# Opening of a two-layer trunk in another order, with part of the first layer's weight tiles cast a second time and written one stage later

## The chip, the cores and the metric

The kernel runs on all 8 cores of one Trainium2 chip. Each core works on its own share and no core waits for another. The time is device microseconds (us) of the slowest core, from one launch; smaller is better. A core has five instruction queues that matter here: PE (TensorE, matrix products), DVE (VectorE), ACT (ScalarE), POOL (GpSimd) and SP (SyncE, which only issues transfers). POOL issues transfers too, among its arithmetic. The transfers of both run on the core's 16 DMA engines.

## The reference

The reference is one inference step of a trunk of two layers, d_model 1024, for 16 prompts of 2048 tokens and 8 samples of 32 tokens; a core has two prompts and one sample. Cut to what matters:

```python
def trunk_layer(x, lp, pos0, past):
    h = rmsnorm(x, lp['g_mix'])
    z = h @ lp['w_in']                                  # (B, T, 2048)
    q, k, v, c_b, c_c, c_h, g_u, g_v, p_in = jnp.split(z, split_points(), axis=-1)
    q, k = partial_rope(q), partial_rope(k)
    o_attn = window_attention(q, k, v, sink)            # 64-token chunks, each sees itself and two before
    o_conv = c_b * causal_dwconv(c_c * c_h, conv_w)     # width 3
    o_gmlp = gelu(g_u) * (w_s @ layernorm(gelu(g_v)) + b_s)   # inside 128-token chunks
    o_pool = (trailing_means(p_in) - p_in) @ pool_w * pool_scale   # windows 2, 4, 8, 16
    x = x + concat([o_attn, o_conv, o_gmlp, o_pool]) @ lp['w_out']
    up = causal_dwconv(rmsnorm(x, lp['g_ffn']) @ lp['w_up'], ffn_conv_w)   # 2 x 2816 columns
    gate, val = jnp.split(up, 2, axis=-1)
    return x + (silu(gate) * val) @ lp['w_down']
```

After two layers follows a last RMSNorm. The caches and states (keys and values, last rows of each convolution and of the pooling) are outputs too. Weights and activations come as f32.

## The kernel before

**Stages.** A core's 4096 prompt tokens are cut into 8 units of 512 tokens. A list of 16 items (unit, layer) says in which order they are worked on: two units of layer 0, the same two of layer 1, then the next two units. Stage 0 is the *opening*: the mixer (everything up to `w_out`) of item 0, together with the 32-token sample part of layer 0. Stage s, from 1 to 16, runs the feed-forward part of item s-1 in 22 slots for the up projection (`slot_up`) and 16 for the down projection (`slot_down`), and threads the mixer of item s between them, so that PE has FFN products to do while the other engines finish a step of the mixer. The opening has no FFN beside it: there PE can only do what the mixer has ready.

**Order.** Each engine has a class with the same methods (`proj_q`, `scores`, `out`, ...), and each engine's program calls `opening`, `slot_up` and `slot_down` and does its own share of each step. So the order of the calls in these three functions is the order of the work on every engine, and semaphores join the engines.

**Names.** `main` is the 512-token part, `samp` the sample. `proj_q`, `proj_k`, `conv_h/c/b`, `proj_u`, `value`, `pool_in` are projections of the normalised input `hnM` (PE); `exps`, `softmax`, `turn`, `attend`, `back` are the steps of attention for one of four 128-row blocks of queries (S0 to S3 below are the `scores` of the four): scores `psb<-kT,qab` on PE, maximum and sums on DVE, exponentials on ACT, transposition of `Pn` to `PT` by PE and ACT, products with `vtm` on PE, division on DVE (`On`), transposition back into `mixT`. `pool_mean` makes the trailing means (`pooled`, DVE) and `pool_out` multiplies them on PE; `gate` and `gated` are the spatial gating; `value_rs` and `value_ln` its layer norm (`lnr`, `gv`, `lnbb`). `out(c)` is output block c of `w_out` and the residual sum. PSUM has 8 banks (`psb`); `bank()` gives a step the bank of a list (`mixer`, or `BANKS["s"]` for scores) that was given away longest ago, and the step waits until that bank's last reader is done.

**Weights.** They lie in tiles: per layer 12 mixer tiles (`wm`, tiles 8 to 11 hold `w_out`), 22 up tiles (`wu`) and 16 down tiles (`wd`), the first two kinds 512 KB each in bf16. At the first use of a layer (items 0 and 2, `cast(i)`) POOL issues a transfer that reads f32 and writes bf16 into SBUF, and SP writes the tile back to DRAM as a bf16 image (`im_m`, `im_u`, `im_d`); every later use is a plain load of the image by SP. A buffer is free for its next tile when PE has used it and, where it was written back, when the store has landed.

```python
def cast(i):
    return i in (0, 2)

def f_put(self, s, t):              # in slot t the tile two slots ahead is stored
    n = (s - 1) * NFT + t + STORE
    if n >= 4 and n < NST * NFT:
        self.f_store(1 + n // NFT, n % NFT)
```

Of the kernel before, what the change touches and what calls it, by code (L numbers as in the profile page):

```python
# [25 lines left out]
NUT = NJ  # L26
NDT = 16
NFT = NUT + NDT
NST = 16
# [13 lines left out]
SWAPM = [i + 8 if i < 8 else (i - 8 if i < 16 else i) for i in range(32)]  # L43
KORDER = [2, 3, 4, 5, 6, 7, 0, 1]
# [183 lines left out]

def early(p):
    return p.x == 0 and p.i >= 2 and p.i != 4  # L230
# [10 lines left out]
class Engine:  # L241
# [9 lines left out]
    norm_acc = proj_q = proj_k = conv_h = conv_c = conv_b = proj_u = gelu_u = value = value_rs = value_ln = constant = offset = gate = gated = pool_in = pool_mean = pool_out = piece  # L251
# [28 lines left out]
    def opening(self, mp):  # L280
# [11 lines left out]
        self.proj_q(main, 0)  # L292
        self.proj_q(main, 1)
        self.proj_k(main)
# [3 lines left out]
        self.norm_rs(samp, "M")  # L298
        self.conv(main, 0)
        self.conv_h(main, 1)  # L300
        self.scores(main, 0)
        self.exps(main, 0)
        self.conv_c(main, 1)
        self.conv_b(main, 1)
        for k in range(8):
            self.norm_hn(samp, "M", k)
# [4 lines left out]
        for tb in range(4):  # L311
            self.value(main, tb)
        self.scores(main, 1)
        self.exps(main, 1)
        self.proj_q(samp, 0)
# [3 lines left out]
        self.softmax(main, 0)  # L319
        self.turn(main, 0)  # L320
# [3 lines left out]
        self.value_rs(main)  # L324
        self.pool_in(main, 0)
        self.attend(main, 0)
        self.scores(main, 2)
        self.exps(main, 2)
        self.pool_in(main, 1)
        self.constant(main)  # L330
        self.softmax(main, 1)
        self.turn(main, 1)
        self.value_ln(main, 0)
        self.value_ln(main, 1)
        self.attend(main, 1)
        self.back(main, 0)
        self.scores(main, 3)
        self.exps(main, 3)
        self.softmax(main, 2)
        self.turn(main, 2)  # L340
        self.value_ln(main, 2)
        self.value_ln(main, 3)
        self.pool_mean(main, 0)
        self.attend(main, 2)
        self.back(main, 1)
        self.softmax(main, 3)
        self.turn(main, 3)
        self.pool_out(main, 0)
        self.pool_mean(main, 1)
# [5 lines left out]
        self.attend(main, 3)  # L355
        self.back(main, 2)
        self.pool_out(main, 1)
        self.gate(main, 0)
        self.gate(main, 1)
        self.gated(main, 0)  # L360
        self.back(main, 3)
        self.gated(main, 1)
        self.history(main)
        self.opening_stores()
        self.value(samp, 0)
        self.pool_in(samp, 0)
        self.pool_in(samp, 1)
        self.out(main, 0)
# [6 lines left out]
        self.value_rs(samp)  # L375
        self.pool_mean(samp, 0)
        self.pool_mean(samp, 1)
        self.out(main, 2)
        self.value_ln(samp, 0)
# [14 lines left out]
        for c in range(4):  # L394
            self.out(samp, c)
        self.norm_sum(main, "F", 0)
        self.norm_rs(main, "F")
        for c in range(4, 8):
            self.out(samp, c)
        self.norm_hn_all(main, "F")  # L400
        for p in mp:
            self.halo(p)
# [4 lines left out]
        self.norm_hn_all(samp, "F")  # L407
        for k in range(3):
            self.m_load(1, k)
# [142 lines left out]
    def slot_down(self, s, d, mp, fp):  # L552
# [141 lines left out]
        if d == 13:  # L694
            self.m_store(s, 11)
# [50 lines left out]
class TensorE(Engine):  # L746
# [37 lines left out]
    def opening(self, mp):  # L784
        self.mixer = [0, 1, 2, 3]
        super().opening(mp)
# [5 lines left out]
    def norm_sum(self, p, kind, k):  # L792
        e, s = self.e, self.s
        if k == 0:
            self.bank("s" if kind == "F" and p.i == 0 and p.sm else "nf" if kind == "F" and not p.sm or p.id == (0, 1) else "m", ("norm", kind) + p.id, s.dve_norm.at(kind, *p.id, 7))
# [20 lines left out]

    def proj_q(self, p, X):
        self.proj(p, "Q%d" % X, X, self.s.dve_mix.at("Q%d" % X, "shuf", *p.id), split=X == 0)

    def proj_k(self, p):  # L820
        self.proj(p, "K", 2, self.s.dve_mix.at("K", "shuf", *p.id))
# [799 lines left out]
class GpSimd(Engine):  # L1621
# [101 lines left out]
    def m_load(self, i, k):  # L1723
        if cast(i) and i:
            self.m_cast(i, k)
# [631 lines left out]
```

## Time and profile before

| | |
|---|---|
| median of 3 runs | 2862.84 us (2860.45, 2862.84, 2872.89) |
| the profiled execution | 2859.81 us |
| its span on the slowest core (core 5) | 2858.0 us |
| spans of the 8 cores | 2848.2 to 2858.0 us |
| granted TensorE clock, mean of each core | 0.985 to 0.987 |
| PE busy | 2699.4 us, 94% of the span |
| DVE, ACT, POOL busy | 67%, 54%, 54% |
| stage 0 (the opening) | 0 to 113.6 us |
| stage 1 | 113.6 to 310.3 us |
| stage 2 | 310.3 to about 507 us |

The profile is one execution on the slowest core; its instructions carry start, duration and what ended the idle time ahead of them. 2859.81 us is the time of that execution as the runs measure it, 1.81 us more than the span from its first to its last instruction. Stages 3 to 16 have the same program in both kernels except for where loads find their images.

### The profile page before, as it was taken

The page shows a single profiled execution, that of the slowest core. Times are in us where ns is not written, and L with a number is a line of the kernel's source. Part 1 is how long each engine was busy: PE and PEld are TensorE (multiplying, and loading weights), DVE is VectorE, ACT ScalarE, POOL GpSimd, SP SyncE. Part 2 cuts the span into 40 slices and gives each one's busy share as a digit, 9 for nine tenths or more (in the row PEclk, how much of TensorE's full clock was granted, in tenths as well). Part 3 has the DMA queues.
Part 4 walks back from the last instruction along what each step waited for, and adds up shares of the span by engine and source line. Part 5 has one row for each costly group of instructions (what it writes and reads, how often), then busy time and mean ns, then how long its engine had stood idle before and what let it go on. Part 6 is the DMA issues. An engine that isn't in the chain of part 4 may idle for free.

```text
span 2858.0 us, 55963 instructions; the slowest of 8 cores (2848.2 to 2858.0 us)
## 1 busy us (share of the span) xinstructions
PE 2699.4 (94%) x14898; PEld 1259.7 (44%) x14898; DVE 1901.7 (67%) x4121; ACT 1533.1 (54%) x3233; POOL 1531.4 (54%) x1656
## 2 busy tenths in 40 slices
PE   6799998889999999999999999999999999999997
PEld 2344444444344444444444444444444444444443
DVE  5675575665866758476675947667594875758573
ACT  3565544644655545455555546555555655545462
POOL 3474654654646546464655646454565645546463
PEclk9899999999999999999999999999999999999999
DMA  9998756997636544443654644354464645454353
GB/s 184 257 206 182 219 136 149 212 203 201 201 127 202 167 149 145 133 158 123 198 171 148 202 132 161 128 168 141 148 202 131 192 129 161 141 153 144 112 184 119
DMA packets 159790, 472.98 MB, mean 165 GB/s; under 512 B 21758, under 2 KB 23424, under 8 KB 159488
## 3 DMA queue, kind: packets, MB, share of 16 engines
q1 hardware_dynamic: 144048, 421.66, 45.9%
q0 software_dynamic: 15440, 47.75, 11.0%
q8 instruction: 133, 2.18, 0.3%
q14 instruction: 169, 1.38, 0.2%
HBM read 451.96 MB, written 65.12 MB: 181 GB/s over the span
## 4 chain that ended last, share of the span: by engine, by line
PE 73%; DVE 11%; issue 7%; ACT 4%; DMA 2%; POOL 2%; DVEq 0%; ACTq 0%; POOLq 0%; SPq 0%
PE psb L1005 29%; PE psb L1053 18%; PE psb L814 10%; PE psb L983 8%; PE psb L851 3%; DVE cc L1600 1%; DVE cc L1596 1%; ACT cc L1066 1%; PE psb L1027 1%; PE psb L1028 1%; ACT L1066 1%; DMA wsM<-im_m 1%; DMA wsF<-wu 1%; DVE ast L1531 1%; PE psb L936 1%
## 5 line engine op out<-in xcount | busy, mean ns | idle before, releaser
L1005 PE MATMUL psb<-hnF,wsF 128*128 128x512 bf16 x4928 | 1098.9, 379 | 23.0 <-DVE fhalo L1606 14.5
L1066 ACT ACTIVATE cc<-psb,coltS 128x512 f32<-128x512 f32 x704 | 478.1, 690 | 522.7 <-PE psb L1005 425.5
L1005 PEld LDWEIGHTS psb<-hnF,wsF 128*128 128x128 bf16 x4928 | 479.3, 98 | 610.5 <-issue 38.5
L1053 PE MATMUL psb<-act,wsF 128*128 128x512 bf16 x2596 | 609.8, 382 | 4.1 <-POOL act L1674 3.2
L1674 POOL TENSOR_TENSOR cc<-cc,ct 128x511 f32<-128x511 f32 x352 | 446.8, 1269 | 179.0 <-DVE fhalo L1606 114.0
L1674 POOL TENSOR_TENSOR act<-cc 128x512 bf16<-128x512 f32 x352 | 461.6, 1314 | 9.3 <-ACT cc L1066 9.2
L814 PE MATMUL psb<-hnM,wsM 128*128 128x512 bf16 x1568 | 370.3, 382 | 14.0 <-DMA wsM<-im_m 4.5
L1053 PEld LDWEIGHTS psb<-act,wsF 128*128 128x128 bf16 x2596 | 246.2, 98 | 289.7 <-issue 18.8
L1596 DVE SCALAR_TENSOR_TENSOR cc<-psb,coltS,cc 128x511 f32<-128x511 f32 x352 | 262.7, 746 | 160.5 <-ACT cc L1066 160.4
L1600 DVE SCALAR_TENSOR_TENSOR cc<-psb,coltS,cc 128x510 f32<-128x510 f32 x352 | 261.9, 744 | 76.8 <-ACT ct L1066 75.2
L1598 DVE SCALAR_TENSOR_TENSOR cc<-psb,coltS,cc 128x510 f32<-128x510 f32 x352 | 263.6, 749 | 37.7 <-DVE cc L1596 1.4
L1674 POOL TENSOR_TENSOR hnM<-hnM 128x512 f32<-128x512 f32 x126 | 159.2, 1267 | 201.2 <-ACT hnM L1066 190.1
L1674 POOL TENSOR_TENSOR cc<-cc,hcon 128x4 f32<-128x4 f32 x264 | 54.0, 204 | 360.7 <-DVE fhalo L1606 360.2
L1066 ACT ACTIVATE ct<-psb,coltS 128x511 f32<-128x511 f32 x352 | 241.2, 685 | 0.0
L814 PEld LDWEIGHTS psb<-hnM,wsM 128*128 128x128 bf16 x1568 | 150.9, 98 | 202.3 <-issue 31.0
L1066 ACT ACTIVATE cc<-cc 128x512 f32<-128x512 f32 x352 | 221.6, 635 | 12.5 <-POOL cc L1674 12.1
L1066 ACT ACTIVATE hnF<-xT 128x512 f32<-128x512 f32 x128 | 80.5, 630 | 270.6 <-DVE xT L1584 263.0
L1584 DVE TENSOR_TENSOR xT<-psb,xT 128x512 f32<-128x512 f32 x128 | 88.4, 691 | 197.0 <-PE psb L983 196.6
L983 PE MATMUL psb<-mixT,wsM 128*128 128x512 bf16 x928 | 213.6, 379 | 0.2
L1674 POOL TENSOR_TENSOR hnF<-hnF 128x512 f32<-128x512 f32 x96 | 121.8, 1269 | 142.3 <-ACT hnF L1066 140.1
L1612 DVE TENSOR_TENSOR xT<-psb,xT 128x512 f32<-128x512 f32 x128 | 88.2, 689 | 163.9 <-PE psb L1053 163.5
L1066 ACT ACTIVATE hnM<-xT 128x512 f32<-128x512 f32 x192 | 118.6, 629 | 123.0 <-DVE xT L1612 98.8
(244 smaller groups left out, 3282.1 us busy)
## 6 DMA issues: line engine op xcount, KB each, us to landing
wsF<-im_u SPq DMA_DIRECT2D x300, 512.0 KB, 4.0
wsM<-im_m SPq DMA_DIRECT2D x168, 512.0 KB, 3.9
wsF<-im_d SPq DMA_DIRECT2D x218, 352.0 KB, 3.1
xT<-x_p SPq DMA_DIRECT2D x64, 256.0 KB, 4.7
y_p<-xT SPq DMA_DIRECT2D x64, 256.0 KB, 2.8
xT<-wu POOLq DMA_DIRECT2D x22, 512.0 KB, 18.9
im_u<-xT SPq DMA_DIRECT2D x22, 512.0 KB, 18.7
wsF<-wu POOLq DMA_DIRECT2D x22, 512.0 KB, 12.2
```

What stands on the lines that cost most here:

```text
L814: ins = e.matmul(b[:, 0:n], lhsT=wt[:, o:o + 128], rhs=p.hnM[:, k, 0:n], start=k == 0, stop=k == 7)
L851: ins = e.matmul(b[0:nt, 0:384], lhsT=h, rhs=w, start=k == 0, stop=k == 7)
L983: ins = e.matmul(b[:, 0:n], lhsT=wt[:, o:o + 128], rhs=p.mixT[:, k, 0:n], start=q == 0, stop=q == 7)
L1005: ins = e.matmul(b[:, p.sm * h * 256:p.sm * h * 256 + n], lhsT=wt[:, o:o + 128], rhs=p.hnF[:, k, 0:n], start=k == 0, stop=k == 7)
L1053: ins = e.matmul(b[:, 0:q.n], lhsT=wt[:, k * 128:(k + 1) * 128], rhs=q.act[:, half * HK + k, 0:q.n], start=half == 0 and k == 0, stop=half ...
L1066: return self.e.activation(out=out, in_=in_, func=func, **kw)
L1584: e.tensor_tensor(out=p.xT[:, c, 0:n], in0=self.ps("wo", *p.id, c)[:, 0:n], in1=p.xT[:, c, 0:n], op=ALU.add).then_inc(*s.dve_x.inc("wo", * ...
L1596: e.scalar_tensor_tensor(out=c[:, 0, 1:n], in0=b0[:, 0:n - 1], scalar=tap[:, 0, j, 1:2], in1=c[:, 0, 1:n], op0=ALU.mult, op1=ALU.add).then ...
L1598: e.scalar_tensor_tensor(out=c[:, 0, 2:n], in0=b0[:, 0:n - 2], scalar=tap[:, 0, j, 0:1], in1=c[:, 0, 2:n], op0=ALU.mult, op1=ALU.add).then ...
L1600: e.scalar_tensor_tensor(out=c[:, 1, 2:n], in0=b1[:, 0:n - 2], scalar=tap[:, 1, j, 0:1], in1=c[:, 1, 2:n], op0=ALU.mult, op1=ALU.add).then ...
L1612: e.tensor_tensor(out=p.xT[:, c, 0:n], in0=self.ps("dn", *p.id, c)[:, 0:n], in1=p.xT[:, c, 0:n], op=ALU.add).then_inc(*s.dve_x.inc("dn", * ...
L1674: return self.e.tensor_tensor(out=out, in0=a, in1=b, op=op)
```

## The change

**The opening's order.** Q0, Q1 and K of `main` are projected together, chunk by chunk of the normalised input (`proj_qk`), and the convolution's H0, C0, B0 follow at once. H1, U0, U1 and the four `value` blocks come ahead of C1 and B1. A new method `psum` lets the opening use up to seven banks for the mixer where it had four. The sample's projections and convolution are moved between attention steps, `pool_in` comes behind the scores of the third block (S2), `pool_mean(main, 1)` with `pool_out(main, 1)` moves behind `gated` and the sample's `value`, the sample's eight `out` come in one piece, and `halo` last.

**Tiles cast twice.** Mixer tiles 8 to 11 of layer 0 are not written at item 0; at item 1 POOL casts them again, and SP writes them then. Of the up tiles of layer 0 the eleven odd ones are not written in stage 1; POOL casts them again in stage 2, and SP writes them there.

```diff
+AGAIN = range(1, NUT, 2)
...
+def m_casts(i, k):
+    return cast(i) or i == 1 and k >= 8
+
+def m_kept(i, k):
+    return k < 8 if i == 0 else m_casts(i, k)
+
+def f_casts(s, t):
+    return cast(s - 1) or s == 2 and t in AGAIN
+
+def f_kept(s, t):
+    return t not in AGAIN if s == 1 else f_casts(s, t)
...
-        self.proj_q(main, 0)
-        self.proj_q(main, 1)
-        self.proj_k(main)
+        self.psum([0, 1, 2, 3, 4, 5, 6], [4, 5, 6, 7])
+        self.proj_qk(main)
+        for name in "HCB":
+            self.conv_in(main, name, 0)
...
-        self.pool_out(main, 0)
-        self.pool_mean(main, 1)
         self.scores(samp, 0)
...
         self.gated(main, 1)
+        self.value(samp, 0)
+        self.pool_mean(main, 1)
+        self.pool_out(main, 1)
         self.history(main)
...
-        if d == 13:
+        if d == (11 if s == 1 else 13):
             self.m_store(s, 11)
...
-        if j == 0 and p.i == 0 and p.x == 0 and j % 4 == 0 and j < 20:
...
+    def proj_qk(self, p):
...
+        for k in range(8):
+            e.wait_ge(*s.dve_norm.at("M", *p.id, k))
+            for x, name in enumerate(names):
+                o = (x % 2) * 1024 + k * 128
+                ins = e.matmul(b[x][:, 0:n], lhsT=self.c.m_tile(p.i, x // 2)[:, o:o + 128], rhs=p.hnM[:, k, 0:n], start=k == 0, stop=k == 7)
...
     def m_load(self, i, k):
-        if cast(i) and i:
+        if m_casts(i, k) and i:
             self.m_cast(i, k)
...
     def f_load(self, s, t):
         c = self.c
-        if s > NST or not cast(s - 1):
+        if s > NST or not f_casts(s, t):
             return
...
     def f_store(self, s, t):
         c = self.c
-        if not cast(s - 1):
+        if not f_kept(s, t):
             return
```

On PE, in the middle of the opening, the program before has these rows. `hnMs` with `wsM`, `wsF` are the sample's projections, `hnM,act` are the two projections P0 and P1 of the pooling, `kT,qab` x4 are the scores S2 and, in the last row, S3.

```order
L814 MATMUL psb<-hnMs,wsM 128x32 x24
L814 MATMUL psb<-hnMs,wsF 128x32 x24
L814 MATMUL psb<-hnM,act 128x512 x8
L954 MATMUL psb<-vtm,PT 128x64 x4
L921 MATMUL psb<-kT,qab 128x192 x4
L814 MATMUL psb<-hnM,act 128x512 x8
L869 MATMUL psb<-bsrS 128x256
L873 MATMUL psb<-wmTS,lnbb 64x128 x4
L936 MATMUL psb<-ident_bf,Pn 128x128 x8
L954 MATMUL psb<-vtm,PT 128x64 x8
L965 MATMUL psb<-ident_bf,On 128x128 x2
L921 MATMUL psb<-kT,qab 128x192 x4
```

The changed program has there, with S2 in the third row and S3 in the last:

```order
L1009 MATMUL psb<-vtm,PT 128x64 x4
L991 MATMUL psb<-ident_bf,Pn 128x128 x8
L976 MATMUL psb<-kT,qab 128x192 x4
L842 MATMUL psb<-hnMs,wsM 128x32 x24
L842 MATMUL psb<-hnMs,wsF 128x32 x24
L842 MATMUL psb<-hnM,act 128x512 x16
L1009 MATMUL psb<-vtm,PT 128x64 x8
L1020 MATMUL psb<-ident_bf,On 128x128 x2
L976 MATMUL psb<-kT,qab 128x192 x4
```

S2 now stands ahead of 48 products of the sample and of both pooling projections.

On DVE, at the end of the opening's mixer, the program before has these rows. `pooled` is what `pool_out` reads, `psb<-psb,coltS,ctab` and `mixT<-psb,ubuf` are the two `gated` steps.

```order
L1507 COPY pinh<-pp 128x15
L1512 SCALAR_TENSOR_TENSOR pooled<-scr,coltS,pp 128x512
L1515 TENSOR_TENSOR ptmp<-scr,coltS 128x16
L1517 TENSOR_TENSOR pooled<-ptmp,pp 128x16
L1531 TENSOR_REDUCE ast<-psb 64x1 x2
L1539 SCALAR_TENSOR_TENSOR ast<-ast,coltS 64x2
L1560 TENSOR_TENSOR On<-psb,ast 128x256
L1572 CAST mixT<-psb 128x2x128
L1480 SCALAR_TENSOR_TENSOR psb<-psb,coltS,ctab 128x2x128 x2
L1485 TENSOR_TENSOR mixT<-psb,ubuf 128x2x2x128
```

The changed program has there:

```order
L1535 SCALAR_TENSOR_TENSOR psb<-psb,coltS,ctab 128x2x128 x2
L1540 TENSOR_TENSOR mixT<-psb,ubuf 128x2x2x128
L1535 SCALAR_TENSOR_TENSOR psb<-psb,coltS,ctab 128x2x128 x2
L1540 TENSOR_TENSOR mixT<-psb,ubuf 128x2x2x128
L1491 COPY stg<-psb 32x128
L1493 BN_STATS st<-gv 32x6
L1495 BN_AGGR mv<-st 32x2
L1562 COPY pinh<-pp 128x15
L1567 SCALAR_TENSOR_TENSOR pooled<-scr,coltS,pp 128x512
L1570 TENSOR_TENSOR ptmp<-scr,coltS 128x16
L1572 TENSOR_TENSOR pooled<-ptmp,pp 128x16
```

The second `pooled` now stands behind both `gated` steps and the statistics of the sample's values.

On POOL, from the end of stage 1 into stage 2, the program before has these rows. `wsM<-wm` are casts of mixer tiles for item 2, `cc` and `act` belong to the up slots of stage 2.

```order
L1674 TENSOR_TENSOR hnF<-hnF 128x512
L1674 TENSOR_TENSOR sq<-hnF 128x512
L1721 DMA wsM<-wm 128x2048
L1674 TENSOR_TENSOR hnM<-hnM 128x512 x2
L1674 TENSOR_TENSOR sq<-hnM 128x512
L1674 TENSOR_TENSOR cc<-cc,hcon 128x2x2
L1674 TENSOR_TENSOR cc<-cc,ct 128x511
L1674 TENSOR_TENSOR cc<-cc,hcon 128x2x2
L1674 TENSOR_TENSOR cc<-cc,ct 128x511
L1674 TENSOR_TENSOR act<-cc 128x512
```

The changed program has there:

```order
L1776 DMA wsM<-wm 128x2048
L1729 TENSOR_TENSOR hnM<-hnM 128x512
L1790 DMA wsF<-wu 128x2048
L1729 TENSOR_TENSOR hnM<-hnM 128x512
L1729 TENSOR_TENSOR sq<-hnM 128x512
L1790 DMA wsF<-wu 128x2048
L1729 TENSOR_TENSOR cc<-cc,hcon 128x2x2
L1729 TENSOR_TENSOR cc<-cc,ct 128x511
L1729 TENSOR_TENSOR cc<-cc,hcon 128x2x2
L1729 TENSOR_TENSOR cc<-cc,ct 128x511
L1729 TENSOR_TENSOR act<-cc 128x512
L1790 DMA xT<-wu 128x2048
```

Three of the eleven casting loads of up tiles (`wu`) are seen here, each behind POOL's arithmetic of the slot ahead of it; the plain loads that they replace stood in SP's queue.

## Rows read from the trace of the kernel before

**Rows 1.** The page: the span, and the chain that ended last by engine.
```profile
span 2858.0 us, 55963 instructions; the slowest of 8 cores (2848.2 to 2858.0 us)
...
PE 73%; DVE 11%; issue 7%; ACT 4%; DMA 2%; POOL 2%; DVEq 0%; ACTq 0%; POOLq 0%; SPq 0%
```

**Rows 2.** Busy time by stretch: the opening's middle, stage 1's and stage 2's up slots.
```profile
core 5: us, PE busy (x) PEld busy (x) DVE busy (x) ACT busy (x) POOL busy (x), PEclk, DMA share, GB/s
52.00:88.00 36.00, 20.86 (x204) 11.63 (x202) 23.66 (x82) 18.19 (x62) 8.65 (x8) 0.67 1.04 242
114.00:235.00 121.00, 110.96 (x818) 53.32 (x816) 93.72 (x274) 78.82 (x192) 86.48 (x133) 0.99 0.95 213
310.00:364.00 54.00, 53.05 (x249) 23.50 (x248) 37.97 (x80) 41.05 (x71) 37.06 (x45) 1.00 0.70 219
```

**Rows 3.** PE in the opening, in order of time: start, duration, instruction, count, idle before.
```profile
19.82 10.51 PE L814 MATMUL psb<-hnM,wsM 128*128 128x512 bf16 x24 [2.43 <-DVE hnM L1340]
...
48.55 1.30 PE L851 MATMUL psb<-wsF,hnM 128*128 128x384 bf16 x7
...
63.19 0.34 PE L921 MATMUL psb<-kT,qab 64*128 64x192 bf16 x4
...
82.19 0.58 PE L904 MATMUL psb<-pooled,wpbS 128*128 128x512 bf16 x1 [3.16 <-ACT ubufs L1066]
...
83.70 0.39 PE L965 MATMUL psb<-ident_bf,On 128*128 128x128 bf16 x2
...
87.78 1.89 PE L983 MATMUL psb<-mixT,act 128*128 128x512 bf16 x8
...
98.49 1.89 PE L983 MATMUL psb<-mixT,act 128*128 128x512 bf16 x8 [2.29 <-DVE On L1560]
...
113.63 0.58 PE L1027 MATMUL psb<-hnF,xT 128*128 128x512 bf16 x1 [0.32 <-DVE hnF L1340]
```

**Rows 4.** DVE in the opening, in order of time.
```profile
23.54 0.74 DVE L1340 SCALAR_TENSOR_TENSOR hnM<-xT,coltS,psb 128x512 bf16<-128x512 f32 x1
...
70.56 1.02 DVE L1531 TENSOR_REDUCE ast<-psb 128x2 f32<-128x384 f32 x2
...
83.60 0.88 DVE L1480 SCALAR_TENSOR_TENSOR psb<-psb,coltS,ctab 128x256 f32<-128x256 f32 x2 [3.70 <-ACT mixT L1066]
...
86.50 0.69 DVE L1485 TENSOR_TENSOR mixT<-psb,ubuf 128x512 bf16<-128x512 f32 x1
...
97.47 0.41 DVE L1461 TENSOR_TENSOR gv<-gv,tabc 32x256 f32<-32x256 f32 x1 [1.50 <-POOL gv L1674]
```

**Rows 5.** A pause of PE in stage 1, and the granted clock (PEclk) behind it.
```profile
236.72 0.38 PE L851 MATMUL psb<-wsM,hnM 128*128 128x384 bf16 x1 [3.49 <-ACT ubuf L1066]
```
```profile
236.90:240.30 3.40, 3.40 (x14) 1.88 (x13) 0.04 (x1) 0.71 (x3) 0.98 (x3) 0.50 0.75 118
```

**Rows 6.** End of stage 1: out blocks 5 and 6 on PE, the addition on POOL.
```profile
290.67 3.61 PE L983 MATMUL psb<-mixT,wsM 128*128 128x512 bf16 x16
```
```profile
282.02 1.27 POOL L1674 TENSOR_TENSOR hnF<-hnF 128x512 f32<-128x512 f32 x1 [0.96 <-ACT hnF L1066]
```

**Rows 7.** The page: queues of SP (q1) and POOL (q0): packets, MB, share of 16 engines.
```profile
q1 hardware_dynamic: 144048, 421.66, 45.9%
q0 software_dynamic: 15440, 47.75, 11.0%
```

**Rows 8.** Casting loads of up tiles, 130 to 180 us: count, size, median us to landing.
```profile
xT<-wu POOLq DMA_DIRECT2D x6, 512.0 KB, 11.0
```

**Rows 9.** Stage 2: tile 9's use on PE; POOL's multiplication ahead of its cast; SP's load.
```profile
341.99 3.61 PE L1005 MATMUL psb<-hnF,wsF 128*128 128x512 bf16 x16
```
```profile
328.33 1.27 POOL L1674 TENSOR_TENSOR act<-cc 128x512 bf16<-128x512 f32 x1
```
```profile
324.48 0.32 SPq L1958 DMA_DIRECT2D wsF<-im_u  x1
```

**Rows 10.** Casting loads of mixer tiles in stage 2, 390 to 431 us.
```profile
wsM<-wm POOLq DMA_DIRECT2D x3, 512.0 KB, 8.3
```

More of the change, by code:

```diff
@@ L298, in opening @@
         self.norm_rs(samp, "M")
+        self.conv_in(main, "H", 1)
+        self.psum([0, 1, 2, 3], [4, 5, 6, 7])
+        self.proj_q(main, 0)
+        self.proj_q(main, 1)
+        self.proj_k(main)
         self.conv(main, 0)
         self.conv_h(main, 1)
[L301 to L306, printed above, removed]
         self.proj_u(main, 0)
@@ L310, in opening @@
         self.offset(main)
-        for tb in range(4):
-            self.value(main, tb)
-        self.scores(main, 1)
+        self.value(main, 0)
+        self.scores(main, 0)
+        self.value(main, 1)
+        for k in range(8):
+            self.norm_hn(samp, "M", k)
+        self.value(main, 2)
+        self.value(main, 3)
+        self.scores(main, 1)
+        self.exps(main, 0)
+        self.conv_in(main, "C", 1)
+        self.conv_in(main, "B", 1)
+        self.conv_c(main, 1)
+        self.conv_b(main, 1)
         self.exps(main, 1)
+        self.psum([0, 1, 2, 3, 4], [5, 6, 7])
+        self.softmax(main, 0)
+        self.turn(main, 0)
         self.proj_q(samp, 0)
@@ L318, in opening @@
         self.state_save("k", samp)
-        self.softmax(main, 0)
-        self.turn(main, 0)
+        self.attend(main, 0)
+        self.turn(main, 1)
+        self.scores(main, 2)
         self.conv(samp, 0)
@@ L323, in opening @@
         self.state_save("c", samp)
[L324 removed]
+        self.exps(main, 2)
         self.pool_in(main, 0)
[L326 to L328 removed]
         self.pool_in(main, 1)
[L330 removed]
         self.softmax(main, 1)
[L332 to L334 removed]
         self.attend(main, 1)
@@ L337, in opening @@
         self.scores(main, 3)
+        self.value_rs(main)
+        self.turn(main, 2)
         self.exps(main, 3)
+        self.constant(main)
         self.softmax(main, 2)
-        self.turn(main, 2)
+        self.attend(main, 2)
+        self.back(main, 1)
+        self.value_ln(main, 0)
+        self.value_ln(main, 1)
+        self.turn(main, 3)
+        self.softmax(main, 3)
+        self.pool_mean(main, 0)
         self.value_ln(main, 2)
         self.value_ln(main, 3)
[L343 to L347, printed above, removed]
+        self.attend(main, 3)
+        self.back(main, 2)
         self.pool_out(main, 0)
-        self.pool_mean(main, 1)
         self.scores(samp, 0)
@@ L375, in opening @@
         self.value_rs(samp)
+        self.value_ln(samp, 0)
         self.pool_mean(samp, 0)
@@ L1943, in m_store @@
         c = self.c
-        if not cast(i):
+        if not m_kept(i, k):
             return
```

78 lines of the change are left out of this document (45 added, 33 removed).

## The prediction

> **What bounds the kernel now.** I read the page first, for the span and the chain that ended last: PE carries 73% of that chain and DVE 11% [rows 1]. So a microsecond counts where PE stands still or runs at half clock, and a transfer counts where PE waits for it. Next I read the busy time by stretch, for the places where PE stands. In the opening from 52 to 88 us PE works 20.86 of 36 us, at a mean granted clock of 0.67, while the DMA engines are full (1.04) [rows 2]. From 114 to 235, beside stage 1's up slots, they are nearly as full (0.95), and PE works 110.96 of 121 us. In stage 2's up slots PE works 53.05 of 54 us with the DMA engines at 0.70: there they have room, and PE has none [rows 2]. Then I read PE and DVE of the opening row by row, since there the order of the calls sets the end [rows 3, 4], and last the transfers: the price of a cast and of a plain transfer on the 16 engines [rows 7], how long one takes to land [rows 8, 10], and when a tile is needed [rows 6, 9].
>
> The opening ends with the first FFN product at 113.63 us [rows 3]. Everything behind it moves with that time, as PE is nearly always busy from there on. So there are three terms: the opening's end, the end of stage 1 and stage 2's up slots.
>
> **Term 1, the opening.** I walked PE and DVE through the new order with durations of the rows before.
>
> Q0, Q1, K: before, 24 products of 10.51 us ended at 30.33, at about half clock [rows 3]; each projection went through all chunks in turn, and the last chunk of `hnM` came at 24.28 (23.54 + 0.74) [rows 4]. Now only the last chunk's three products and a small backlog lie behind it: I take 27.0. From there 20.7 us of projections follow without a wait of weight: H0, C0, B0, H1, U0, U1, C1 and B1 at eight products in about 1.89 us [rows 3], or 1.8 in a run, make 14.2; four `value` blocks at 1.30 [rows 3] make 5.2; the sample's sums 1.3. With the first scores C1 and B1 are done at 48.2. The turn of block 0, the sample's queries and keys, and the first `attend` take 3.8 more, an estimate from the same steps' small products, so S2 comes at 52.0 where it came at 63.19 [rows 3].
>
> Of this 11 us lead a part goes at once: the sample's convolution and both pooling projections, which stood ahead of S2 or just behind it, now lie between S2 and S3. On DVE the reduction of S3 comes at 62.75 by the walk, where it came at 70.56 [rows 4]: a lead of 7.8.
>
> From that reduction to the last `gated` DVE before worked from 70.56 to 87.19 (86.50 + 0.69) with one idle time of 3.70: 12.9 us of work [rows 4]. The new order puts behind S3's reduction also the second block's division and copy, the zeroed constant and the first two layer norms (3.1 us), and ahead of the second `pooled` the sample's value statistics (0.9 us): 16.9 us, and no gap is left, as PE is ahead. The second `pooled` is ready at 62.75 + 16.9 = 79.7. Its product W1 came at 82.19 [rows 3]: a lead of 2.5 where attention had 10.7. (The turn of the last block, at 83.70 before [rows 3], comes at 73.0 by the walk.)
>
> PE has then stood some 3 us. A pause of 3.49 us in stage 1 was followed by 3.40 us at a granted clock of 0.50, the 1.2 GHz level [rows 5], so I let `out(0)`, eight products, take 3.4 us where it took 1.89. It runs from 80.5 to 83.9; before it ended at 89.67 [rows 3], since the sample's products stood ahead of it. The lead is 5.7 there. That a pause brings the slower clock is also what the Trainium skill tells, "TensorE: Matmul & The Clock Gate", section "HAM oscillation — how this bites in real kernels"; the trace agrees with the 0.50 just named, and at full clock `out(0)` would end 1.5 us sooner.
>
> Last, the sample's layer norm. DVE is in order, and its addition `gv<-gv,tabc` waits for POOL, which has three casting loads and the multiplication to issue first (97.47 before, with 1.50 idle [rows 4]). `value_ln(samp)` now stands ahead of the residual additions of `out(2)` on, so DVE is held until 92.9, and `out(4)` starts at 94.6 instead of 98.49 [rows 3]. From there on both orders have the same work: the end moves by **-4** (113.63 to 109.7). Bounds: if none of the lead is given back, -10.7; if DVE is held 5 us longer, +1.
>
> The opening also loses six stores to DMA engines that are full [rows 2]. I give that nothing: what PE waits for there is DVE, ACT and POOL. The cover is that each tile lands ahead of use by more than the change moves its use; if a `w_out` tile came late, it would cost PE the few us of the lead.
>
> **Term 2, stage 1.** A plain 512 KB transfer costs 0.459 x 2858.0 us / 421.66 MB x 0.524 MB = 1.63 us of all 16 engines, a casting one 0.110 x 2858.0 / 47.75 x 0.524 = 3.45 [rows 7]. Stage 1 loses nine stores of up tiles (14.7 us), and gains four casts in place of plain loads (7.3) and four stores (6.5): the sum of transfers is the same. The up slots get emptier, which I price at nothing, as PE there waits for other engines. The end gets fuller, and one tile is near: POOL issues tile 11 behind the addition that ends at 283.29 [rows 6]. A cast takes 8.3 us [rows 10] or 11.0 where the engines are full [rows 8], so it lands at 291.6 to 294.3. `out(6)`, its first user, is the second half of the row from 290.67, at 292.5 [rows 6]. **+1**, between 0 and +4 (several casts at once).
>
> **Term 3, stage 2.** Eleven casts replace plain loads (11 x 1.82 = 20.0 us) and eleven stores are added (17.9): 37.9 us of all engines, over 22 slots of about 3.5 us (a tile's 16 products are a row of 3.61 [rows 9], the last overlapped by the next). In the 54 us of [rows 2] some 7.7 of the eleven fall, 26.6 us, upon 0.70 x 54 = 37.8: 64.4 us of transfers in 54. So the up slots are overfull by 10.4 us in that stretch, 14.8 over all 77 us, unless the lead of the loads takes it in. SP's lead was long: it issued tile 9 at 324.48, and PE used it at 341.99, 17.5 us later [rows 9]. A cast has less, as it stands behind POOL's arithmetic: tile 9 goes out behind the multiplication that ends at 329.60 [rows 9], 12.4 us ahead of use, and takes 8.3 to 11.0. It still comes 1.4 us early or more. SP's store of the same tile waits for that landing with the next plain loads queued behind it, and they have 17.5 us. **+2**, nearer to the lower bound of 0, since each single tile is in time; the upper bound is +15, all of the excess.
>
> By the Trainium skill, "DMA: Bandwidth & Descriptors", section "Issuing engines are not separate DMA queues", transfers that POOL issues run on the same 16 engines as SP's and interleave with them. The 11.0 us of a cast in a full stretch [rows 8] agree. By that rule moving loads to POOL wins no room, and the excess of 14.8 us would be felt in full; this is rival B.
>
> **Sum.** -4 + 1 + 2 = -1 upon the profiled execution's 2859.81: 2858.8. The two lower runs shown (2860.45 and 2862.84) have a mean 1.8 above the profiled one, so I give 2861. No change is anything within 0.5%, 14.3 us, about what a measurement of this kernel can tell.
>
> **Rivals.**
> A, the lead is kept. If `pooled` is not what PE waits for, or DVE gets through its row faster, the opening ends up to 10.7 us sooner: 2859.8 - 10.7 + 1.8 = 2851, with no loss in stage 2. For it: PE is idle 15 us from 52 to 88 [rows 2]. Against it: the row of DVE work above has no gap. To pass 14.3 us stage 1 would have to give 4 us more through its emptier transfers.
> B, slower: stage 2's up slots are bound by transfers. It decides where a cast takes longer than the 12.4 us of its lead. Then PE waits at each odd tile, up to the excess: -4 + 1 + 15 = +12, 2873; with the opening's gain gone too, 2877. For it: 64.4 us of transfers in 54. Against it: stage 1 filled the engines to 0.95 with all 22 tiles cast and stored, and PE kept busy [rows 2].
> C, the new order moves nothing: DVE's row sets the end of the opening, its lead of 2.5 at W1 is lost in the sample's layer norm, and the transfers are hidden: 2859.8 + 0 to 3 + 1.8 = 2862 to 2865.
>
> **Chances.** The forecast (net -6 to +4) 0.50, A 0.20, B 0.17, C 0.13. A passes the bound on the fast side in four of ten of its cases, 0.08; B on the slow side in about half of its cases, 0.09; the rest, 0.83, is within 0.5%. The range goes from just beyond A's 2851, to 2849, to B's 2873.
>
> **What would show it.** S2 near 52 and S3's reduction near 63; W1 waiting for DVE's `pooled` near 80, with a half-clock `out(0)` behind it; first FFN product near 110. Casts `wu` in stage 2 that land within 12 us, and PE waits of a `wsF<-wu` there that add up to 2 us. I am wrong if the first FFN product comes before 105 or after 114, if PE waits over 6 us for tiles in stage 2, or if stages 3 to 16 differ by more than a few us.

## The result and the profile after

The changed kernel takes 1.0059 times the time of the kernel before, 95% interval 1.0041 to 1.0077: **about 17 us slower**. That is just over the bound of 0.5%, though the interval reaches below it. The forecast was 2861 us in a range of 2849 to 2873; the runs have a median of 2880.14 us (2877.4 to 2889.16). In some executions of most kernels here one die or both ran at a lower clock and the time was up to 16% longer; ratios and stage times below leave these out.

Where the time went shows best by stages. Each is the time on one core from the first FFN product of a stage to the next (stage 0: from the start), as a mean over the eight cores of the one profiled execution, worked out from PE's rows. The expectations below name some of these times, rounded a little differently.

| | stage 0 | stage 1 | stage 2 | stage 3 |
|---|---|---|---|---|
| before | 115.1 | 197.0 | 193.3 | 197.2 |
| after | 116.7 | 207.7 | 200.3 | 195.9 |
| forecast of the difference | -4 | +1 | +2 | 0 |
| measured difference | +1.6 | +10.7 | +7.1 | -1.3 |

By themselves the differences of stages 0 and 3 say little. In the kernel before the opening ended at 112.0 to 117.3 us, core by core, and the mean of stage 3 lies anywhere from 195.9 to 201.0 us in the profiles of this document.

The slowest core of the profiled execution, core 0, is not the one to read: together with core 1 it was granted a lower clock in stage 2 than the others, and both were 208 us in that stage, where the other six had a mean of 197.8, 4.6 us above the kernel before. That clock is not what made the kernel slower: five of its eight executions have no core below 0.981, and they took 2877.4 to 2881.2 us.

```profile
core 0: 2886.5 us, clock 0.972
core 1: 2881.9 us, clock 0.973
...
core 5: 2865.5 us, clock 0.984
```

I read core 5, which is also the core of the rows of before. The page's span and chain, to set beside [rows 1], are those of core 0:

```profile
span 2886.5 us, 55945 instructions; the slowest of 8 cores (2864.0 to 2886.5 us)
...
PE 75%; DVE 10%; issue 6%; ACT 4%; DMA 3%; POOL 2%; DVEq 0%; ACTq 0%; POOLq 0%; SPq 0%
```

Core 5 by stretch: the opening's middle, stage 1's up slots, the rest of stage 1, the first 54 us of stage 2.

```profile
core 5: us, PE busy (x) PEld busy (x) DVE busy (x) ACT busy (x) POOL busy (x), PEclk, DMA share, GB/s
52.00:88.00 36.00, 21.25 (x205) 11.53 (x204) 24.18 (x83) 15.91 (x56) 8.65 (x8) 0.67 1.04 241
118.00:239.00 121.00, 113.71 (x817) 53.99 (x815) 93.33 (x273) 77.10 (x188) 85.19 (x128) 0.95 0.74 152
239.00:323.00 84.00, 72.27 (x552) 36.26 (x553) 37.35 (x86) 32.31 (x88) 38.55 (x50) 0.94 0.90 189
323.00:377.00 54.00, 49.12 (x227) 21.47 (x226) 33.30 (x70) 37.93 (x66) 37.29 (x48) 1.00 1.00 251
```

Against [rows 2] the opening's middle is the same: 21.25 us of PE work for 20.86, the clock at 0.67 in both. Stage 1's up slots got the relief (DMA 0.74 for 0.95), where PE did not need it. In stage 2 the DMA engines went from 0.70 to 1.00, and PE fell from 53.05 to 49.12 us of work in 54.

The 0.70 of [rows 2] is a mean, and it hides where the room was. The kernel before, core 5: the end of stage 1, then the first 21 us of those 54 and the other 33:

```profile
257.00:310.00 53.00, 50.75 (x404) 25.44 (x402) 28.89 (x63) 18.56 (x46) 26.57 (x28) 1.00 0.95 198
310.00:331.00 21.00, 21.00 (x100) 9.47 (x99) 13.50 (x30) 14.15 (x24) 11.29 (x14) 1.00 0.98 300
331.00:364.00 33.00, 32.05 (x151) 14.02 (x149) 24.47 (x51) 26.91 (x47) 25.77 (x32) 1.00 0.53 167
```

From the end of stage 1 to six up slots into stage 2 the engines were all but full before anything was added.

**The end of stage 1.** What PE waited for on core 5 from 240 to 326 us, the longest sum, and then rows of PE, POOL and SP:

```profile
PE psb L1038 <- DMA wsM<-wm: 6.2, 1, 6.2
```
```profile
303.79 1.01 PE L1038 MATMUL psb<-mixT,wsM 128*128 128x512 bf16 x2 [6.20 <-DMA wsM<-wm]
```
```profile
288.26 0.57 POOL L1776 DMA_DIRECT2D wsM<-wm  x1
```

Tile 11 went out at 288.26, and its user, `out(6)`, stood until 303.79: the cast took 15 us, where I had 8.3 to 11.0. The wait costs more than its 6.20 us, since PE goes on at the half clock (0.50) behind it:

```profile
303.79:306.50 2.71, 2.71 (x7) 1.02 (x8) 0.00 (x0) 0.00 (x0) 0.00 (x0) 0.50 0.98 205
```

On all eight cores PE waited for this tile, 6.1 to 8.4 us. Transfers on core 5 from 260 to 325 us: count, size, median us to landing.

```profile
wsM<-wm POOLq DMA_DIRECT2D x5, 512.0 KB, 13.2
im_m<-wsM SPq DMA_DIRECT2D x4, 512.0 KB, 14.1
```

In the kernel before, in the corresponding 257 to 310 us, the same kinds of tile took:

```profile
wsM<-wm POOLq DMA_DIRECT2D x3, 512.0 KB, 10.3
wsM<-im_m SPq DMA_DIRECT2D x1, 512.0 KB, 8.6
```

The single plain load there is tile 11. SP had issued it at 280.49:

```profile
280.49 0.32 SPq L1930 DMA_DIRECT2D wsM<-im_m  x1
```

So it landed at 289.1, 3.4 us ahead of `out(6)` at 292.5 [rows 6]. On this core that slack was all there was.

**Stage 2.** Transfers of the changed kernel, core 5, 326 to 365 us:

```profile
wsF<-wu POOLq DMA_DIRECT2D x3, 512.0 KB, 10.9
im_u<-wsF SPq DMA_DIRECT2D x3, 512.0 KB, 13.2
wsF<-im_u SPq DMA_DIRECT2D x3, 512.0 KB, 16.0
xT<-im_u SPq DMA_DIRECT2D x2, 512.0 KB, 16.4
```

Before, in the same slots, 313 to 352 us:

```profile
wsF<-im_u SPq DMA_DIRECT2D x8, 512.0 KB, 5.9
```

On this core the casts land in time. SP's plain loads take 16 us, almost all of their 17.5 us, and PE waits 1.8 us for one of them. It loses as much in another way. POOL could not issue the cast of tile 9 before the store of tile 3, the tile ahead of it in its buffer, had landed; and behind that cast in POOL's program stand the squares of the sample, which PE sums. POOL's row, and then PE's:

```profile
347.49 0.59 POOL L1790 DMA_DIRECT2D wsF<-wu  x1 [5.12 <-DMA im_u<-wsF]
```
```profile
351.37 0.18 PE L828 MATMUL psb<-sq,ones_bf 128*128 128x32 bf16 x1 [1.70 <-POOL sq L1729]
```

Before, PE waited 0.9 us in stage 2 for POOL's squares on every core. On the six cores with the full clock it now waits 1.3 to 4.5 us, 3.5 in the mean, and for tiles 0.9 in the mean. On all six, tile 9's cast goes out 0.5 us after tile 3's store has landed. So the hold of POOL is the larger part there.

**The opening.** PE and DVE on core 5 in order of time, to set beside [rows 3] and [rows 4]:

```profile
22.69 7.33 PE L856 MATMUL psb<-hnM,wsM 128*128 128x512 bf16 x24 [5.34 <-DMA wsM<-wm]
...
80.34 0.48 PE L906 MATMUL psb<-wsF,hnMs 128*32 128x384 bf16 x1 [2.32 <-ACT ubufs L1121]
...
86.09 0.59 PE L959 MATMUL psb<-pooled,wpbS 128*128 128x512 bf16 x1 [3.03 <-DVE vtm L1634]
86.47 3.62 PE L1038 MATMUL psb<-mixT,act 128*128 128x512 bf16 x8
...
100.73 2.53 PE L1038 MATMUL psb<-mixT,act 128*128 128x512 bf16 x8
...
117.17 0.58 PE L1082 MATMUL psb<-hnF,xT 128*128 128x512 bf16 x1 [0.33 <-DVE hnF L1395]
```
```profile
55.32 0.34 PE L976 MATMUL psb<-kT,qab 64*128 64x192 bf16 x4
```
```profile
66.52 1.01 DVE L1586 TENSOR_REDUCE ast<-psb 128x2 f32<-128x384 f32 x2
...
83.84 0.28 DVE L1491 COPY stg<-psb 32x128 f32<-32x128 f32 x1 [2.11 <-ACT gv L1121]
...
85.77 0.17 DVE L1572 TENSOR_TENSOR pooled<-ptmp,pp 128x16 bf16<-128x16 f32 x1
...
98.66 0.41 DVE L1516 TENSOR_TENSOR gv<-gv,tabc 32x256 f32<-32x256 f32 x1 [1.50 <-POOL gv L1729]
```

S2 has its lead (55.32 for 63.19), S3's reduction keeps half of it (66.52 for 70.56), and the second pooling product has none left: 86.09 for 82.19. (Its wait is put down to a copy of `vtm` that DVE did at the same moment; the second `pooled` ended at 85.94.)

### The profile page after: what moved, and what is told of

The parts are those of the page before. It is cut to its first block, busy times and chain, and to the rows that moved or that the text cites. A ratio compares the mean times of both kernels' runs of the same rounds, so it can differ in the third digit from the quotient of the medians.

```text
span 2886.5 us, 55945 instructions; the slowest of 8 cores (2864.0 to 2886.5 us)
## 1 busy us (share of the span) xinstructions
PE 2729.3 (95%) x14898; PEld 1267.9 (44%) x14898; DVE 1898.1 (66%) x4121; ACT 1530.6 (53%) x3233; POOL 1538.6 (53%) x1671
## 4 chain that ended last, share of the span: by engine, by line
PE 75%; DVE 10%; issue 6%; ACT 4%; DMA 3%; POOL 2%; DVEq 0%; ACTq 0%; POOLq 0%; SPq 0%
PE psb L1060 32%; PE psb L1108 18%; PE psb L842 10%; PE psb L1038 8%; PE psb L906 3%; DVE cc L1655 1%; DVE cc L1651 1%; PE psb L1082 1%; PE psb L1083 1%; DMA wsM<-wm 1%; ACT L1121 1%; ACT cc L1121 1%; DMA wsM<-im_m 1%; DVE psb L1535 1%; ACT ct L1121 1%
## 5 line engine op out<-in xcount | busy, mean ns | idle before, releaser
L1060 PE MATMUL psb<-hnF,wsF 128*128 128x512 bf16 x4928 | 1112.8, 383 | 19.4 <-DVE fhalo L1661 12.3
L842 PE MATMUL psb<-hnM,wsM 128*128 128x512 bf16 x1544 | 362.3, 381 | 8.1 <-DVE mixT L1481 3.0
L1729 POOL TENSOR_TENSOR hnM<-hnM 128x512 f32<-128x512 f32 x126 | 159.2, 1268 | 199.0 <-ACT hnM L1121 188.9
## 6 DMA issues: line engine op xcount, KB each, us to landing
im_u<-wsF SPq DMA_DIRECT2D x24, 512.0 KB, 12.6
```

The source lines that it names most:

```text
L842: ins = e.matmul(b[:, 0:n], lhsT=wt[:, o:o + 128], rhs=p.hnM[:, k, 0:n], start=k == 0, stop=k == 7)
L1060: ins = e.matmul(b[:, p.sm * h * 256:p.sm * h * 256 + n], lhsT=wt[:, o:o + 128], rhs=p.hnF[:, k, 0:n], start=k == 0, stop=k == 7)
L1729: return self.e.tensor_tensor(out=out, in0=a, in1=b, op=op)
```

## The experiments

Theory T: transfers made the loss, those of the out tiles at the end of stage 1 and those of the up tiles in stage 2; the opening's order did little. Its rivals are that the new order is the cause (O) and that the up tiles are the larger part (S). Each run's ratio is against the kernel before on the same chip; stage times are means over the cores of one profiled execution, on four chips in all.

**1. The order alone.** Against the kernel before:
```diff
-        self.proj_q(main, 0)
-        self.proj_q(main, 1)
-        self.proj_k(main)
+        self.psum([0, 1, 2, 3, 4, 5, 6], [4, 5, 6, 7])
+        self.proj_qk(main)
...
```


> The opening's new order alone, all tiles cast once and stored as before. Theory T (the loss of 17 us is made by transfers: out tile 11 lands 6 to 8 us late at the end of stage 1, and stage 2's up slots wait for loads; the opening itself costs only about 2 us): 0 to +4 us against the kernel before, stage 1 as long as before (196 to 198 us). Rival O (the new order is the cause, by a later end of the opening and what follows from it in stage 1): +10 us or more, and stage 1 longer than 203 us.

Ratio 1.0002 (0.9991 to 1.0013); stage 0 117.7, stage 1 197.7, stage 2 192.9. The order costs 2.6 us in its own stage, and stages 1 and 2 are as before. Every run below with the opening of the changed kernel has 117.2 to 117.9 us in stage 0, so the sign is safe, though the cores of before lie far apart. O falls.

**2. The tiles alone**, under the order of before. Against the kernel before:
```diff
+AGAIN = range(1, NUT, 2)
...
+def m_casts(i, k):
+    return cast(i) or i == 1 and k >= 8
...
```


> The opening's order as before, the four out tiles and eleven up tiles cast again and written one stage later. Theory T: +12 to +17 us against the kernel before, with the wait of PE for out tile 11 of 6 to 8 us in stage 1 and a stage 2 that is 3 to 7 us longer. Rival O: within 4 us of the kernel before.

Ratio 1.0044 (1.0030 to 1.0058), 12.6 us; stages 115.6, 208.1, 199.2. What PE waited for at the end of stage 1, core 5:

```profile
PE psb L1000 <- DMA wsM<-wm: 8.0, 1, 8.0
```

The loss is there without the new order. The wait is 8.0 to 10.0 us over the cores, longer than T's 6 to 8.

**3. The up tiles again, the out tiles not.**
```diff
 def m_casts(i, k):
-    return cast(i) or i == 1 and k >= 8
+    return cast(i)
...
```


> The changed kernel with the four out tiles cast and stored once at item 0, as before; only the eleven up tiles are cast again. Theory T, in which tile 11 is the larger part: +5 to +9 us against the kernel before, no wait of PE for a mixer tile in stage 1. Rival S (the up tiles' casts in stage 2 are the larger part, as rival B of the prediction said): +12 us or more, stage 2 as long as in the changed kernel.

Ratio 1.0027 (1.0015 to 1.0038), 7.7 us; stages 117.4, 197.7, 201.8. Stage 1 is whole again. In stage 2 PE waits on every core for casts or plain loads of up tiles (0.7 to 4.5 us), mostly for casts, and 2.4 to 4.3 us for POOL's squares.

**4. The out tiles again, the up tiles not.**
```diff
-AGAIN = range(1, NUT, 2)
+AGAIN = ()
```


> The changed kernel with all 22 up tiles stored in stage 1 and loaded plainly in stage 2; only the four out tiles are cast again. Theory T: +9 to +13 us against the kernel before, tile 11 as late as in the changed kernel, stage 2 at most 1 us longer than before (193 us). Rival S: 0 to +5 us.

Ratio 1.0037 (1.0024 to 1.0050), 10.6 us; stages 117.5, 208.1, 193.0. With run 3 this shows where each part stands: the four out tiles cost 10.4 us in stage 1, the eleven up tiles 8.9 in stage 2. S falls, as it had +12 or more for run 3 and 5 at most here. That the four are the larger part is likely and not shown: the intervals of the two ratios overlap. Nor do the parts add up to the whole. Together with the out tiles the up tiles cost stage 2 only 6.0 us in run 2 and 4.6 on the six cores of the changed kernel; why they cost more alone, no run shows.

**5. Only out tiles 9 to 11 again**, so that tile 11's buffer has no write-back ahead of it.
```diff
-    return cast(i) or i == 1 and k >= 8
+    return cast(i) or i == 1 and k >= 9
...
```


> Only out tiles 9, 10 and 11 are cast again; tile 8 is stored at item 0 as before and loaded plainly at item 1, and no up tile is cast again. Tile 11 takes tile 8's buffer, so its cast no longer waits for a write-back of tile 8. Theory W (that wait for the write-back makes about 5 us of the lateness): stage 1, 208.1 us with four tiles (mean over the cores), falls to 199 to 204 us, PE's wait for tile 11 from 6 to 8 us to 0 to 4. Rival K (the transfers at the end of stage 1 are too many, the wait for the write-back costs nothing): 206 us or more.

Ratio 1.0033 (1.0020 to 1.0047); stage 1 205.0 us, cores from 199.9 to 208.3. It is between W and K: by itself this run settles nothing. On cores 0, 2 and 5 PE still waits 2.7 to 7.2 us, and POOL issues tile 11 no sooner: 171.0 us after the stage's start in the mean of all cores, 170.9 in run 4. So the write-back wait was not much of it.

**6 and 7. Only the late, only the early odd up tiles**, out tiles as in run 3. Run 6, and then run 7:
```diff
-AGAIN = range(1, NUT, 2)
+AGAIN = range(9, NUT, 2)
```
```diff
-AGAIN = range(1, NUT, 2)
+AGAIN = range(1, 9, 2)
```


> The new opening with the out tiles as before; of the up tiles only the seven odd ones from 9 on are cast again in stage 2. Theory B1 (only the first third of stage 2's up slots is overfull, with what is left over from the end of stage 1): stage 2 193 to 196 us (201.7 with all eleven, 192.9 with none), the time within 3 us of the kernel with the order alone. Rival B2 (each casting load and store costs its share, since the whole run of up slots is overfull): stage 2 about 198 us, 7/11 of the 8.8 us.

> The same with only the four odd tiles 1 to 7 cast again. Theory B1: stage 2 199 to 202 us, nearly all of the loss with four of eleven tiles. Rival B2: about 196 us, 4/11 of the 8.8 us.

Run 6: ratio 1.0008 (0.9998 to 1.0018), stage 2 192.6. Run 7: 1.0018 (1.0008 to 1.0028), stage 2 196.3. Seven late tiles cost nothing, four early ones 3.5 us. So the place is the first third of the slots, as B1 says and as the 0.98 there in the kernel before agrees with; but its size is B2's, 3.5 of the 8.9 us. The two parts do not add up. The traces show a good part of why: the up tiles go round six buffers, so tile 9 takes the buffer of tile 3, and only with both cast again does its cast wait for a store. In run 3, core 5:

```profile
341.02 0.59 POOL L1790 DMA_DIRECT2D wsF<-wu  x1 [6.73 <-DMA im_u<-wsF]
```

PE's wait for POOL's squares, 3.9 us there in the mean, is 0.9 on every core in runs 6 and 7. That is 3.0 of the 5.4 us; the rest stays open.

**8. The second pooling back in its place**, from run 1.
```diff
         self.pool_out(main, 0)
+        self.pool_mean(main, 1)
         self.scores(samp, 0)
...
         self.gelu_u(samp)
+        self.pool_out(main, 1)
...
         self.value(samp, 0)
-        self.pool_mean(main, 1)
-        self.pool_out(main, 1)
```


> The opening's new order alone, with the second pooling mean and its product put back to their places of before, ahead of the gates and of the sample's values. Theory P (the product waits on DVE behind the statistics of the sample's values, which wait for ScalarE; this and the half clock behind the pause cost 3 to 5 us): stage 0 falls from 117.7 us (mean over the cores) to 112.5 to 115. Rival Q (the first half of the opening decides: all three first projections wait for the second weight tile): stage 0 stays at 117 us or more.

Stage 0 115.1 us, 2.6 less, at the edge of what P gave; the ratio, 1.0014 (0.9987 to 1.0041), is too wide to say more. The product then comes at 77.74 on core 5 in place of 86.09:

```profile
77.74 0.58 PE L942 MATMUL psb<-pooled,wpbS 128*128 128x512 bf16 x1 [1.10 <-DVE pooled L1555]
```

**9. Only out tile 11 again.**
```diff
-    return cast(i) or i == 1 and k >= 8
+    return cast(i) or (i, k) == (1, 11)
...
```


> Only out tile 11 is cast again; tiles 8 to 10 are stored at item 0 and loaded plainly at item 1, and no up tile is cast again. One cast and one store are all that is added to the end of stage 1, and the buffer's tile before it has no write-back. Theory G (the cast goes out behind POOL's arithmetic, some 7 us later than SP's plain load did, and takes longer in full DMA engines; that alone makes tile 11 late): stage 1 201 to 206 us (197.7 with none, 205.0 with three, 208.1 with four), PE waits 2 to 6 us for the tile. Rival M (the number of casts and stores makes it late, each one its share): 200 us or less.

Ratio 1.0004 (0.9994 to 1.0014), stage 1 198.6, and PE hardly waits for the tile (0.6 to 1.3 us on four of the eight cores). G, which I held, falls: going out behind POOL's arithmetic does not by itself make the tile late. M is left: the number of transfers.

**10 and 11. Q0, Q1 and K one after the other**, with the second pooling late (10) and in its old place (11).
```diff
-        for k in range(8):
-            e.wait_ge(*s.dve_norm.at("M", *p.id, k))
-            for x, name in enumerate(names):
...
+        for x, name in enumerate(("Q0", "Q1", "K")):
+            self.proj(p, name, x, self.s.dve_mix.at(name, "shuf", *p.id), split=x == 0)
```


> The opening's new order alone, but Q0, Q1 and K are projected one after the other again, so that Q0 needs only the first weight tile and DVE can begin its rotation before all three are done. Theory Q1 (the joint projection holds DVE's first rotation by about 4 us, 29.6 against 25.1 before): stage 0 from 117.7 us to 112 to 115.5. Rival Q2 (that delay is made up for later, since the second pooling product and the sample's layer norm set the end): stage 0 116.5 or more.

> The new order with both put back: Q0, Q1 and K one after the other, and the second pooling mean and product in their old places; tiles as before. Theory Q1 with P: both gains add, stage 0 from 117.7 us to 109 to 112.5, against 115.0 before: the kernel would be 2 to 6 us faster than the kernel before. Rival Q2: stage 0 at 114 to 116, as with the pooling alone, and no gain on the kernel before.

Run 10: ratio 1.0001 (0.9991 to 1.0012), stage 0 116.3, 1.4 us less: between Q1 and Q2, close to Q2. Run 11: 0.9998 (0.9988 to 1.0008), stage 0 114.3, in Q2's range. The joint projection costs little, as later waits set the end (in run 10 the second pooling product on core 5 still came at 84.95). With both put back stage 0 is 0.8 us shorter than before, less than the cores differ by. In run 11 two cores ended the opening at 110.3 and 111.9 us and then took 204 to 205 us for stage 1. On core 6, one of them, PE waited for POOL, and POOL for a store; PE's wait first, then POOL's row:

```profile
PE psb L811 <- POOL sq L1702: 9.4, 1, 9.4
```
```profile
148.97 0.59 POOL L1763 DMA_DIRECT2D wsF<-wu  x1 [8.68 <-DMA im_u<-wsF]
```

POOL's next cast needs the buffer of tile 4, whose store is still under way, and the squares for PE are queued behind that cast. An early end of the opening is not needed for it: in run 10 core 4 ended the opening at 115.5 us, and its POOL waited 5.9 us for a store of an up tile, its PE 6.7 us for the squares.

**12 and 13. Casts without the added stores**: the tiles are stored at first use as before, and also cast again. The first function is run 12's, the second run 13's.
```diff
 def m_kept(i, k):
-    return k < 8 if i == 0 else m_casts(i, k)
+    return cast(i)
...
 def f_kept(s, t):
-    return t not in AGAIN if s == 1 else f_casts(s, t)
+    return cast(s - 1)
```


> The new opening, no up tile cast again. Out tiles 8 to 11 are stored at item 0 as before and also cast again at item 1, with no second store: the casts of the changed kernel without its stores at the end of stage 1. Theory C (the casts fill the DMA engines there): stage 1 at 205 us or more (208.1 with casts and stores, 197.7 with neither), and a wait of PE for tile 11. Rival R (the write-backs fill them, and hold the casts behind them): stage 1 at 201 us or less.

> The new opening, out tiles as before. The eleven odd up tiles are stored in stage 1 as before and also cast again in stage 2, with no store in stage 2. By the price of 1.82 us more for a cast and 1.63 us for a store, 20.0 of the 37.9 us of added transfers stay. Theory C: the casts alone, which go out behind POOL's arithmetic, keep most of the loss, stage 2 at 198 us or more (201.7 with both, 192.9 with neither). Rival R (the stores are what overfills the first third): 195 us or less.

Run 12: ratio 1.0014 (0.9996 to 1.0032), stage 1 203.4: between C and R, 5.7 us from casts and 4.7 from stores. PE waits for tile 11 on all cores, 1.5 to 6.2 us; core 0:

```profile
PE psb L1038 <- DMA wsM<-wm: 4.6, 1, 4.6
```

Run 13: 1.0018 (1.0001 to 1.0035), stage 2 195.1, 2.3 of 8.9 us: nearly R. In the up slots the write-backs are the larger part. They do two things, which this run takes away together: they load the engines, and they hold buffers that POOL's next casts need. PE's wait for POOL's squares is back at 0.9 us on all eight cores.

The out tiles follow one sum. Each cast adds 1.82 us to the engines and each store 1.63 [rows 7], in a stretch that was all but full already, and tile 11 had 3.4 us of slack. Tile 11's own store is left out, as it goes out only when the tile has landed (303.61 on core 5). The last two columns are means over the cores:

| added ahead of tile 11 | us added | less 3.4 | PE's wait for tile 11 | stage 1 over run 1's 197.7 |
|---|---|---|---|---|
| 1 cast (run 9) | 1.82 | none | 0.5 | 0.9 |
| 4 casts (run 12) | 7.3 | 3.9 | 4.2 | 5.7 |
| 3 casts, 2 stores (run 5) | 8.7 | 5.3 | 4.9 | 7.3 |
| 4 casts, 3 stores (run 4) | 12.2 | 8.8 | 8.3 | 10.4 |

The stage loses more than the wait; the half clock behind the wait is part of that. Nothing in the sum is fitted, but the slack is one core's, and four points of one profile each agree with it rather than prove it.

**14 and 15. The repaired order of run 11 with a few of the up tiles left unwritten and cast again**: tiles 4 and 5 in run 14, tiles 4 to 7 in run 15.
```diff
+AGAIN = (4, 5)
```


> The new order with the joint projection and the second pooling put back, as in the run before that had stage 0 at 114.3 and stage 1 at 200.2 us, two cores at 204 to 205; and up tiles 4 and 5 not stored in stage 1 but cast again in stage 2. On those two cores POOL's next cast waited 8.6 us for the store of tile 4, with the sums of squares for PE queued behind it. Theory D (that store holds the cores that end the opening early, and without it their lead stays): no core over 201 us in stage 1, its mean 197 to 198.5, stage 2 193 to 195, the time 1 to 5 us below the kernel before. Rival E (the next store in line holds them instead, or stage 2 takes it back): stage 1 stays at 199.5 or more, or stage 2 at 196 or more, no gain.

> The same with up tiles 4 to 7 not stored in stage 1 and cast again in stage 2. Theory D: stage 1 as with two tiles, 197 to 198.5, stage 2 195 to 198 as four early casts and stores cost some 3.4 us there; within 3 us of the kernel before. Rival E: stage 1 at 199.5 or more, 3 us or more slower than the kernel before.

Run 14: ratio 0.9998 (0.9983 to 1.0013), stages 114.8, 197.8, 193.9, no core over 198.6 in stage 1. Run 15: 1.0000 (0.9984 to 1.0016), stages 114.8, 198.5, 195.1. By stages D is right: no core stands in stage 1 any more. The time is the same as before all the same: stage 3 took 200.3 and 199.0 us for 197.2, which I cannot tell from what it varies by (195.9 to 201.0). No version here is measurably faster than the kernel before.

## Why the prediction was wrong

**Term 2 is the step that failed most: +1 forecast, +10.7 measured.** I counted four casts and four stores, had their price right, and set them against nine stores that fall away in the up slots: "the sum of transfers is the same". But the stores fall away before 239 us and the casts come after it, where the engines were already full (0.95), and nothing can be moved between the two stretches. For the cast itself I took durations of other stretches, 8.3 and 11.0 us; in its own it took 15. And I left out that PE, once it has waited, goes on at the half clock, which term 1 had reckoned with. The upper bound of +4 had the same fault. Runs 2, 4, 9 and 12 show it.

**Term 1: -4 forecast, +1.6 measured** (+2.6 with the order alone; on core 5, which I walked, 117.17 against 109.7 forecast and 113.63 before). Two sub-steps missed. The projections ended at 30.0 and not at 27.0, since the joint products wait for both weight tiles: PE starts at 22.69 where it started at 19.82 [rows 3]. With that S3's reduction was 3.8 us later than in the walk; putting the three back in turn gave 1.4 us of the stage (run 10). The other is "no gap is left" on DVE: the second `pooled` stands behind the sample's value statistics, these behind ScalarE's copy, and that behind a PE that had itself waited for ScalarE (80.34). DVE idled 2.11 us there, its stretch took 19.4 us for the 16.9 of the walk, and the product came at 86.09, not 79.7. Run 8 gives back 2.6 us of the stage. The half-clock `out(0)` was there (3.62 us at a granted clock of 0.50, forecast 3.4), 6 us later than I had it, and `out(4)` came at 100.73 where I had 94.6. From there to the end it took 16.4 us for 15.1 before, where I had the same work.

**Term 3: +2 forecast, +7.1 measured**, of which the low clock of cores 0 and 1 makes 2.5; 4.6 on the other six cores, 6.0 in run 2, 8.9 in run 3. Two steps failed. I spread the 0.70 evenly over the 54 us, when the first 21 were at 0.98 and had no room: there lies the loss (runs 6 and 7). And I let the excess vanish in the loads' lead, since each cast went out when POOL's arithmetic was done. I put the wait for the buffer at nothing, though a buffer is free only when its store has landed: POOL's cast of tile 9 waited 5.12 us for that, and PE for the squares behind it. Run 13, without the stores, has no such wait. The plain loads beside the casts took 16 us where they had taken 5.9, so their lead of 17.5 us was spent too. Rival B had the excess and the sign. Its waits for casts are there in run 3 on every core, but in the changed kernel on one core alone; it did not see POOL held by the stores. And it did not see the out tiles. Its 2877, with the opening's gain gone, came within 3 us of the median, but for other reasons: it put all of the loss in stage 2.

What held: PE bound, the lead of S2 (7.9 of the 11 us), the half clock behind the pause, and the relief of the up slots, worth nothing. The prices of 1.63 and 3.45 us fit what the out tiles cost. The rule that transfers of POOL and SP share the same engines (the Trainium skill, "DMA: Bandwidth & Descriptors", section "Issuing engines are not separate DMA queues") stood in the prediction as the ground for B. The trace bears it out: where POOL's casts and SP's stores were added, SP's own loads took nearly three times as long (16.0 for 5.9 us).

## What to carry to other kernels

Set an added transfer against the free time of the DMA engines in the stretch where it lands, and against the slack of the one tile that is nearest to its use there; a saving in another stretch pays for none of it. Take the free time slot by slot, as a mean share hides a stretch that is full. When the engines are full, every transfer in flight gets slower, so ask which tile has the least lead, not whether the moved one is in time. An added store also holds its buffer, and a cast that waits for the buffer holds all of POOL's arithmetic behind it. And in a walk through an in-order engine, an instruction costs its wait as well as its work: before moving something behind a step, look for what that step itself waits for.

## What the hardware showed unasked

A plain 512 KB load took 16 us at a DMA share of 1.01, in slots where it had taken 5.9 at 0.78. A store could take longer still: in run 11 the store of up tile 4 landed 37 us after its issue. And within one execution two cores of a die were granted less clock (0.972 and 0.973) than the other six (0.982 to 0.986). It is one stretch of some 160 us, from 312 to 473 us, at 0.81, neither the 0.50 nor the 1.00 of other stretches. Core 0 and core 2 in a part of it, with the columns of the stretches above:

```profile
325.00:430.00 105.00, 104.82 (x456) 44.43 (x455) 74.33 (x167) 59.21 (x101) 62.21 (x77) 0.81 0.86 205
```
```profile
325.00:430.00 105.00, 95.03 (x496) 43.44 (x504) 79.79 (x180) 61.32 (x106) 65.96 (x81) 1.00 0.87 217
```

Core 0's PE was busy for 104.82 of 105 us at a clock of 0.81, core 2's for 95.03 at 1.00, and before it PE had waited 7.7 us for tile 11 on core 0 and 7.6 on core 2, so pauses of PE do not explain it; what does, no run here shows.
